# Branch masks as rows of the score product, and retention's values projected by token

**Profile.** The page is one execution under the profiler, slowest core; times in us unless marked ns, Lnnn a source line. Parts: engine busy times, 40 slices in busy tenths (PEclk is TensorE's granted clock), DMA queues, the critical chain, the costliest instruction groups (busy, mean ns, idle before and its releaser), DMA issues.

```text
span 2313.2 us, 34116 instructions
## 1 busy us (share of the span) xinstructions
PE 2288.1 (99%) x11062; PEld 1818.0 (79%) x11062; DVE 1089.6 (47%) x1867; ACT 855.2 (37%) x1297; POOL 1181.4 (51%) x1554
## 2 busy tenths in 40 slices
PE   8999999999999999999999999999999999999997
PEld 6777876678888888877688888888777788888886
DVE  5468865444412314536755243354356755242444
ACT  4354454454322214323343222245333343232254
POOL 5446653345555455644355556556534256555563
PEclk9999999999999999999999999999999999999999
DMA  4221122123223222333223322223332223323222
GB/s 170 85 91 51 56 64 72 57 84 126 100 91 109 89 93 100 103 128 110 92 74 99 109 91 100 91 82 110 101 130 91 81 100 97 103 91 109 81 92 82
DMA packets 66855, 218.85 MB, mean 95 GB/s; under 512 B 8240, under 2 KB 8624, under 8 KB 66752
## 3 DMA queue, kind: packets, MB, share of 16 engines
q1 hardware_dynamic: 57888, 196.87, 25.8%
q10 hardware_dynamic: 8864, 20.62, 2.8%
HBM read 211.14 MB, written 2.13 MB: 92 GB/s over the span
## 4 chain that ended last, share of the span: by engine, by line
issue 42%; POOL 39%; PE 14%; DVE 2%; POOLq 1%; ACT 1%; DMA 1%; DVEq 0%; ACTq 0%; SPq 0%
POOL w_lo L2049 38%; PE acc L321 4%; PE acc L323 4%; PE acc L322 4%; POOLq L2096 1%; PE sc L510 1%; PE po_pt L645 0%; PE po_pt L467 0%; PE sc L645 0%; PE po_pt L446 0%; POOLq L2045 0%; DMA x<-in_x 0%; DMA raw<-in_w_ple_gate 0%; POOLq L2057 0%; DVE x_queries L1622 0%
## 5 line engine op out<-in xcount | busy, mean ns | idle before, releaser
L2049 POOL TENSOR_TENSOR w_lo<-raw,w_hi 128x256 fp32r<-128x256 f32 x1486 | 1133.3, 795 | 1063.6 <-ACT w_hi L847 1060.1
L321 PE MATMUL acc<-act_hi,w_hi 128*128 128x512 f32 x1696 | 673.1, 397 | 8.7 <-DVE act_lo L1382 7.9
L323 PE MATMUL acc<-act_hi,w_lo 128*128 128x512 f32 x1696 | 662.2, 390 | 0.0
L322 PE MATMUL acc<-act_lo,w_hi 128*128 128x512 f32 x1696 | 661.5, 390 | 0.0
L847 ACT CAST w_hi<-raw 128x1024 fp32r<-128x1024 f32 (+1 forms) x388 | 390.8, 1017 | 407.0 <-PE acc L323 231.9
L321 PE MATMUL acc<-y_hi,w_hi 128*128 128x512 f32 x1068 | 421.1, 394 | 0.0
L323 PE MATMUL acc<-y_hi,w_lo 128*128 128x512 f32 x1068 | 416.0, 390 | 0.0
L322 PE MATMUL acc<-y_lo,w_hi 128*128 128x512 f32 x1068 | 415.7, 389 | 0.0
L321 PEld LDWEIGHTS acc<-act_hi,w_hi 128*128 128x128 f32 x1696 | 319.2, 188 | 79.3 <-issue 9.8
L323 PEld LDWEIGHTS acc<-act_hi,w_lo 128*128 128x128 f32 x1696 | 319.0, 188 | 67.9
L322 PEld LDWEIGHTS acc<-act_lo,w_hi 128*128 128x128 f32 x1696 | 319.4, 188 | 65.8 <-issue 1.9
(11 more groups left out here) (320 smaller groups left out, 2098.8 us busy)
## 6 DMA issues: line engine op xcount, KB each, us to landing
raw<-in_w_ffn_wide SPq DMA_DIRECT2D x120, 512.0 KB, 3.3
raw<-in_w_in SPq DMA_DIRECT2D x102, 512.0 KB, 3.3
raw<-in_w_rest SPq DMA_DIRECT2D x72, 512.0 KB, 3.3
raw<-in_w_gate SPq DMA_DIRECT2D x24, 512.0 KB, 3.3
raw<-in_w_ple_gate SPq DMA_DIRECT2D x16, 512.0 KB, 3.3
raw<-in_w_branch SPq DMA_DIRECT2D x24, 256.0 KB, 2.7
raw<-in_w_ffn_narrow SPq DMA_DIRECT2D x16, 384.0 KB, 3.0
swap<-wab ACTq DMA_DIRECT2D x64, 64.0 KB, 2.0
```

The source lines that it names most:

```text
L321: nc.tensor.matmul(dst, w[0], src[0], start=start, stop=False)
L322: nc.tensor.matmul(dst, w[0], src[1], start=False, stop=False)
L323: return nc.tensor.matmul(dst, w[1], src[0], start=False, stop=stop)
L2049: last = nc.gpsimd.tensor_tensor(w_lo[:, slot, cut], raw[:, slot % 2, cut], w_hi[:, slot, cut], ALU.subtract)
```

**Starting point.**

- median of three runs: 2314.82 us (2314.68 to 2314.84)
- profiled execution, its own time: 2314.96 us
- its span: 2313.2 us
- TensorE matmul busy: 2288.1 us, 99%
- VectorE busy: 1089.6 us, 47%
- ScalarE busy: 855.2 us, 37%
- GpSimd busy: 1181.4 us, 51%
- granted TensorE clock: 0.998 of full speed

**Reference program.**

```python
def mla_attention(...):                 # third branch of the first block, 8 heads
    s = (einsum('bqhd,bkhd->bhqk', q_nope, k_nope)
         + einsum('bqhr,bkr->bhqk', q_rope, k_rope)) * scale
    s = where(key_chunk[None, :] <= q_chunk[:, None], s, -inf)   # chunks of 64 tokens
    return einsum('bhqk,bkhd->bqhd', softmax(s), v)

def second_block(...):                  # for each of two layers
    fq, fk, fv, f_logit, rq, rk, rv, rg = split(rms_norm(h) @ w_in)
    fox = forgetting_attention(fq, fk, fv, f_logit + forget_bias)      # 8 heads of 64
    ret = chunkwise_retention(rotary(rq), rotary(rk) * 64 ** -0.5, rv, log_gamma)
    ret = head_group_norm(ret)          # (y - mean) * rsqrt(var + eps) of each head
    h = h + concat([fox, silu(rg) * ret]) @ w_out
    ...
```

**Modification.** Three things. The third branch's mask no longer is a product of the identity with a mask: the rotary part of queries and keys, 32 rows of a head, gets 32 more rows that hold indicators and mask values, loaded by eight small transfers, so that one product of 64 rows gives both. Retention's values are projected by token, like the forgetting values, ahead of the softmax pairs, scaled and centred by VectorE as each tile is evicted; the transposes and the centring in the retention stage go, and the scores there take turns in five banks instead of four. The forgetting pairs keep three panels of guests each, with shares 4, 4, 5, 6, 5 (6, 5, 5, 4, 4 in the last pair), and in all but the last pair the second projection and both rotations move one query tile later.

```diff
-O_FL, O_F, O_R, O_O = 0, 1, 13, 29
+O_FL, O_F, O_RV, O_R, O_O = 0, 1, 13, 17, 29
...
-    decay_tile = [wb[:, 2:4, :]] + [alias(f"decay{p}", "act_lo", [P, 2, T], skip=(p - 1) * 2 * T * 4) for p in range(1, PAIRS)]
-    wide_probs = [alias("wide_probs_a", "x", [P, 2, WIDE]), alias("wide_probs_c", "wb", [P, 2, WIDE]),
-                  alias("wide_probs_f0", "y_lo", [P, 2, WIDE], skip=4 * T * 4), alias("wide_probs_f1", "act_lo", [P, 2, WIDE])]
-    v_ret = [vcur[:, :, :], kcur[:, 0, :].rearrange("p (t f) -> p t f", f=P)]
+    decay_tile = [wb[:, 2:4, :]] + [alias(f"decay{p}", "act_lo", [P, 2, T], skip=2 * p * T * 4) for p in range(1, PAIRS)]
+    wide_probs = [alias("wide_probs_a", "x", [P, 2, WIDE]), alias("wide_probs_c", "y_hi", [P, 2, 12 * T]),
+                  alias("wide_probs_f0", "y_lo", [P, 2, WIDE], skip=4 * T * 4), alias("wide_probs_f1", "act_lo", [P, 2, WIDE], skip=T * 4)]
...
-    values_hi = alias("values_hi", "act_hi", [P, 3, T], skip=5 * T * 4)
-    values_lo = alias("values_lo", "act_lo", [P, T], skip=7 * T * 4)
+    values_late = alias("values_late", "act_hi", [P, TT, T], skip=5 * T * 4)
+    values_r = [values_early, values_late]
...
+    c_query, c_key = wb[:, 0:4, :], wb[:, 4:6, :]
...
-    lev_bank = [sc[:, 0, :], sc[:, 1, :], acc[:, 2, :], acc[:, 3, :]]
-    value_bank = acc[:, 0, :]
+    lev_bank = [sc[:, 0, :], sc[:, 1, :], acc[:, 2, :], acc[:, 3, :], acc[:, 0, :]]
...
+            for j in range(2):
+                load_of_group(0, j, N_MB, 8)
+            sp.wait_ge(S("b_y"), PAIRS)
+            for group in range(4):
+                rows, odd = slice(group * ROPE, (group + 1) * ROPE), 1 - group % 2
+                sp.dma_start(c_query[rows, odd:4:2, :], dram["c_masks_q"]).then_inc(S("c_masks"), 16)
+                sp.dma_start(c_key[rows, odd, :], dram["c_masks_k"]).then_inc(S("c_masks"), 16)
+            for j in range(2, 4):
+                load_of_group(0, j, N_MB, 8)
+            load_groups(7, N_MB + 4, 10)
...
-            def add_mask(qt, which):
-
-                for hh in range(2):
-                    nc.tensor.matmul(sc[:, hh, qt * P:(qt + 1) * P], consts_r[:, 0, :], consts_r[:, which, :],
-                                     start=False, stop=True).then_inc(S("soft_s"), 1)
...
-                        at = HD * hh + ROPE * (p % 2)
-                        rows = slice(at, at + ROPE)
-                        nc.tensor.matmul(sc[:, hh, 0:kw], qcur[rows, p // 2, cut], kcur[rows, 0, 0:kw],
-                                         start=False, stop=False)
-                    add_mask(qt, 1)
+                        rows = slice(HD * hh, HD * hh + HD)
+                        nc.tensor.matmul(sc[:, hh, 0:kw], c_query[rows, p, cut], c_key[rows, p % 2, 0:kw],
+                                         start=False, stop=True).then_inc(S("soft_s"), 1)
...
             SHARES8 = (6, 7, 7, 6, 6)
+            SHARES_F = [(4, 4, 5, 6, 5)] * (PAIRS - 1) + [(6, 5, 5, 4, 4)]
             SHARES6 = (4, 5, 4, 6, 5)
...
-            pe.wait_ge(S("c_kr"), 1)
-            pe.wait_ge(S("mask_rounded"), 2)
+            pe.wait_ge(S("c_masks"), 8 * 16)
             for p in range(PAIRS):
-                pe.wait_ge(S("c_qr"), p // 2 + 1)
+                if p < 2:
+                    pe.wait_ge(S("c_kr"), p + 1)
+                pe.wait_ge(S("c_qr"), p + 1)
                 softmax_pair(p + 4, scores_c(p), merge_group(p * 4 + N_MB, 4), SHARES6, S("c_v"), 1)
...
                 value_tiles(layer, N_BLOCK1 + O_F + 8, attn_in, attn_base)
+                value_tiles(layer, N_BLOCK1 + O_RV, attn_in, attn_base)
                 pe.wait_ge(acc_free, layer + (N_BLOCK1 + O_F + 8 + 4))
                 pe.wait_ge(S("const_loaded"), 48)
                 for p in range(PAIRS):
                     pair = l * 4 + p
-                    softmax_pair(pair + 8, scores_f(p), guest_panels(layer + p * 4 + (N_BLOCK1 + O_R), O_R, attn_in, attn_base),
-                                 SHARES8, acc_free, layer + (N_BLOCK1 + O_F + 12 + 4))
+                    softmax_pair(pair + 8, scores_f(p), guest_panels(layer + p * 3 + (N_BLOCK1 + O_R), p * 3 + O_R, attn_in, attn_base),
+                                 SHARES_F[p], acc_free, layer + (N_BLOCK1 + O_F + 12 + 4))
...
-                        pe.wait_ge(S("r_sfree", 4), pair * 8 + 2 * jt + 2)
+                        pe.wait_ge(S("r_sfree", 5), pair * 8 + 2 * jt + 2)
                         for hh in range(2):
                             u = 2 * jt + hh
                             rows = slice(HD * hh, HD * hh + HD)
-                            nc.tensor.matmul(lev_bank[u % 4][:, 0:T - jt * P],
+                            nc.tensor.matmul(lev_bank[(pair * 8 + u) % 5][:, 0:T - jt * P],
...
-                def values_r(p):
-                    pair = l * 4 + p
-                    pe.wait_ge(S("r_rotused"), pair * 2 + 2)
-                    if p:
-                        pe.wait_ge(S("r_v"), pair)
-                    transpose_values("r", pair, value_bank, value_tile_r(l, p))
-
                 def outputs_r(p):
                     pair = l * 4 + p
+                    pe.wait_ge(S("r_centred"), l * TT + TT)
...
-                                                        v_ret[p % 2][:, jt, rows], s_ret[p % 2][hh][:, at:at + P],
+                                                        values_r[l][:, jt, p * P + HD * hh:p * P + HD * hh + HD], s_ret[p % 2][hh][:, at:at + P],
...
-                values_r(0)
                 scores_r(0, (0, 1))
                 fox(0, (0, 1))
                 scores_r(0, (2, 3))
                 for p in range(1, PAIRS):
-                    values_r(p)
                     scores_r(p, (0, 1))
                     outputs_r(p - 1)
                     scores_r(p, (2, 3))
```

ScalarE's and VectorE's part, and the data:

```diff
                 load_sums(0)
+                for j in range(4):
+                    high(half, full, N_BLOCK1 + O_RV + LOOK + j)
...
-                        if qt in (2, 3):
-                            j = qt - 2
+                        if qt in (2, 4 if p + 1 < PAIRS else 3):
+                            j = int(qt > 2)
                             act.wait_ge(S("r_qk"), pair * 2 + (j + 1))
                             for to in range(0, P, HD // 2):
                                 at = to ^ (HD // 2)
                                 act.dma_start(swapped[l][j][to:to + HD // 2, :], wab[at:at + HD // 2, p + (r_query, r_key)[j], :]
                                               ).then_inc(S(f"r_swap{j}"), 16)
...
-                        if qt < 4:
-                            high(half + p * 2, full + p * 4, N_BLOCK1 + O_R + LOOK + qt)
+                        if qt < 3:
+                            high(half, full, p * 3 + (N_BLOCK1 + O_R + LOOK) + qt)
...
-                act.wait_ge(S("soft_pv", 1), l * 4 + 8 + PAIRS + 1)
+                if l:
+                    act.wait_ge(S("soft_pv", 1), l * 4 + 8 + PAIRS + 1)
...
-            def value_tiles(layer, first, i):
+            def factor_columns(i):
 
                 dve.wait_ge(S("col_t"), i + 1)
                 v.tensor_copy(rstd_cols[:, :, :], pt[:, :].rearrange("p (t f) -> p t f", f=P)[:, :, 0:1])
                 dve.drain()
+
+            def centred(tile):
+
+                heads = tile.rearrange("p (h f) -> p h f", f=HD)
+                dve.drain()
+                v.tensor_reduce(head_sums[:, :, 0], heads, AX.X, ALU.add, negate=True)
+                dve.drain()
+                v.scalar_tensor_tensor(heads, head_sums[:, :, :].broadcast_to([P, HEADS, HD]), 1.0 / HD, heads,
+                                       ALU.mult, ALU.add)
+                dve.drain().then_inc(S("r_centred"), 1)
+
+            def value_tiles(layer, first, group, dst, centre=False):
+
                 for t in range(TT):
                     if t < TT - 1:
-                        dve.wait_ge(S("v_tile"), i * 3 + t + 1)
+                        dve.wait_ge(S("v_tile"), group * 3 + t + 1)
                     else:
                         dve.wait_ge(gemm_done, panel_done(layer + (first + 3)))
-                    v.tensor_scalar(wv[:, t, :], acc[:, (first + t) % 4, :], rstd_cols[:, t, :], None,
+                    v.tensor_scalar(dst[:, t, :], acc[:, (first + t) % 4, :], rstd_cols[:, t, :], None,
                                     ALU.mult).then_inc(acc_free, 1)
+                    if centre:
+                        centred(dst[:, t, :])
 
...
-            v.tensor_tensor(key, key, turned_key, ALU.add).then_inc(S("c_kr"), 1)
+
+            def joined(dst, a, b, odd, signal):
+
+                for group in (odd, odd + 2):
+                    rows = slice(group * ROPE, (group + 1) * ROPE)
+                    last = v.tensor_tensor(dst[rows], a[rows], b[rows], ALU.add)
+                last.then_inc(S(signal), 1)
+
+            joined(c_key[:, 0, :], key, turned_key, 0, "c_kr")
             dve.wait_ge(gemm_done, panel_done(N_UP + 2))
...
```

(81 more changed lines are left out.)

**Forecast.** TensorE was taken to bound the kernel almost everywhere (99% busy). Removed work and two kinds of new waits summed to -10.5 + 9 + 9, some 7 us slower, 2322 us, with 2312 to 2330 us expected.

**Outcome.** The kernel now needs 0.56% more time.

| | before | after |
|---|---|---|
| median, five runs each | 2314.82 us (2313.42 to 2315.01) | 2327.35 us (2325.59 to 2328.69) |
| profiled execution, its own time | 2314.96 us | 2328.47 us |
| its span | 2313.2 us | 2326.7 us |
| granted clock, mean | 0.998 | 0.996 |

The ratio is 1.0056, 95% interval 1.0045 to 1.0067: 12.5 us slower. The page's first lines after the change, with each engine's busy time and share: TensorE works 5.7 us less than before and the span is 13.5 us longer, so the loss is waiting, or work at a lower clock.

A forecast was written before the change was run, and what follows sets the result against it.

The forecast's parts named there:

- The wait itself: Ahead of each layer's first forgetting softmax: VectorE's centring makes TensorE wait about 4.6 us a layer, 9 us in all.
- Fewer guests at a pair's start: At forgetting-pair boundaries: four guests leave 1.4 us of VectorE's 5.0 us uncovered; six boundaries, rotation delay included, about 9 us.
- the late rotation: At a forgetting pair's end: the second rotation, moved behind the swap's transfers, may delay VectorE by another 1.5 us.
- The gains: Third branch's mask matmuls 4.3 us, retention's transposes 4.6 us and its idle time behind VectorE 1.6 us: about 10.5 us removed.

**Why the prediction was right in its direction and short by 5 us.**

The forecast was 2322 us, about 7 us slower, in a range of 2312 to 2330 us: 10.5 us removed and 18 us of new waits. The kernel took 2327.35 us, 12.5 us more than before.

The main cause of the slowdown is shown: VectorE centres retention's values ahead of the first forgetting pair of each layer, TensorE runs out of work for 4.4 us, and its clock is granted at half behind that wait. With the centring alone moved into the pairs the kernel took 2315.58 us instead of 2327.35 us, although that opened a new wait of 1.5 us a layer. Of the 22 us that the change loses in the forgetting pairs, the wait and the half clock behind it are about 14.5 us.

- **The wait itself was sized well.** Forecast: four tiles at 2.35 us while TensorE finishes one every 1.36 us, 4.6 us of waiting a layer. Measured: 2.42 us a tile and 4.39 us of waiting in each layer. Six guests ahead of the wait, as in the kernel before, would by estimate have covered 2 x 0.68 us of it; that wasn't tried.
- **The clock was left out, and this is the step that failed.** The forecast counted a TensorE wait as its own length. Behind the wait the granted clock was 0.50 (1.2 of 2.4 GHz) over 5.7 us of work in one layer and 6.3 us in the other, with matmuls 0.43 us apart instead of 0.23 us. Half of such a stretch is lost, about 3 us a layer, 6 us in all. With the wait filled by 19 matmuls a layer whose results nobody reads the clock stayed full, the forgetting pairs were 6.7 us shorter in all (1.0 us of it a later wait), and the kernel took 2318.61 us. The Trainium skill describes this (TensorE: Matmul & The Clock Gate, "What's actually happening"): a gate passes part of the clock's pulses by how busy the array has been. Under "Terms" it puts the penalty at the throttled time times (1 - K/N), half of it at this level. The trace agrees: 2.85 us by that rule for the 5.7 us, and the pairs of that layer were 2.75 us shorter with the wait filled. The rule is applied here to the work alone: in the first layer the last microsecond of the wait stood at half clock too, and nothing was lost in it.
- **Fewer guests at a pair's start: right; the late rotation: nothing.** Forecast: 1.4 us at each of four boundaries, 5.6 us, and up to 1.5 us more at a boundary from the rotation moved to the pair's end, 9 us in all. Measured: 1.46 us at each of the four and 0.2 to 0.4 us at the other two, 6.4 us in all. The late rotation cost nothing at the boundaries: VectorE stood waiting for the next scores. With six guests first in the second and third pair the waits fell to 2.3 us and the kernel to 2320.99 us; of the 6.4 us gained, about 2 us are shorter half-clock stretches in the first pairs. One wait had no term: in the second layer's last pair VectorE waited 1.6 us for the swapped halves of the second rotation, evicted retention's gate late, and TensorE waited 1.0 us ahead of retention's first scores.
- **The gains: right in sum, not in parts.** Forecast 4.3 us for the mask, 6.2 us for retention (4.6 us of transposes and 1.6 us of idle time behind VectorE). The third branch got 6.8 us shorter, since the two products left beside the mask's shrank too, and it starts 1.2 us later; the mask rows alone on the old kernel gave 6.6 us (2307.97 against 2314.54 us). Retention gained 2.6 us a layer, 5.2 us. Its idle time behind VectorE did not go: TensorE waits there for the decayed scores, 1.8 us in both layers now and 1.6 us before.

Sum: -6.8 + 1.2 - 5.2 + 10.6 + 11.3 = +11.1 us by stages, against 12.5 us in the medians and 13.5 us between the two profiled executions. Between those, the other 2.4 us lie at the kernel's start (0.9 us) and between the stages: a wait of 0.7 us for low parts of weights from GpSimd in the first layer that the kernel before doesn't have, one of 0.95 us for ScalarE instead of 0.30 us late in that layer, and smaller ones. What makes them wasn't tried and stays open.

That the forecast missed by only 5 us is partly luck: the clock (about 6 us) and the wait ahead of retention (1.0 us) were not in its sum, while the waits at the pairs' boundaries were put 2.6 us too high.

**What to carry to other kernels.**

Work moved off the busiest engine must be placed as well as counted: here the centring that was taken out of retention landed just where TensorE had four pieces of work left before it needed VectorE's answer, and the same operations spread over the pairs cost 12 us less. Price an idle stretch of TensorE with the clock behind it: here 4.4 us of waiting cost about 7 us. When several edits come together, time each alone: one part here was worth 6.6 us, and the sum hid it.

**What the runs showed of the hardware that was not expected.**

- Two waits of the same length, 4.39 us, were followed by different stretches at half clock: 5.7 us of work in the change and 3.4 us in the run with six guests first in the second and third pair, at the same place of the first layer (6.3 and 4.4 us in the second). The waits of 1.5 us and less within the pairs left the clock at full (mean 0.999 over the run with the centring inside the pairs, which has only such waits there).
- Raising the second score product of the third branch from 32 to 64 rows and dropping the 128-row mask product behind it saved 0.48 us in a 384-column query tile where the mask product alone held TensorE for 0.28 us; the other 0.20 us are the two remaining products, which take 0.75 and 0.74 us instead of 0.85 and 0.84 us. The Trainium skill (TensorEngine Tiling (Array Packing), "Key Properties") says that a change of the tiling mode drains TensorE. The trace agrees with it in direction: the rows of the products went 64, 32, 128 before and 64, 64, 128 after, one change fewer, and 0.20 us went. No run here separates the mode from the rows.
